# Reordering at the edges of the stages: input squares, first scores, and two weight loads in a decoder trunk on one core

## The diff under test

The token squares of both halves run back to back on ScalarE with the table of the square root loaded before them; the roots move between the input copies on VectorE; TensorE turns the sample rows before the second half and sums the second roots inside it, into bank 6 rather than 3. For the first pair VectorE copies the latent queries before the first maxima. For the later pairs the first scores stand behind two of the four groups of values. In the last pair two of the four own-weight loads go from ScalarE's queue to SyncE's, and the weights, sums and sample values of the sample tokens come one row tile later.

```diff
@@ -104,7 +104,7 @@
 LAST_PAIR = [(0, 0), (0, 1), (1, 0), (0, 2), (1, 1), (1, 2)]
 ADDS = [n - 2 if i in BY_PE else n - 1 for i, n in enumerate(NORMS)]
 ADD_BASE = [NC * sum(ADDS[:i]) for i in range(len(NORMS) + 1)]
-SS_BANKS = {0: (7, 3, 7), 1: (7, 3, 7), 2: (7, 3, 5), 3: (7, 5, 6), 4: (3, 4, 7), 5: (7, 3, 5), 6: (7, 3, 5)}
+SS_BANKS = {0: (7, 6, 7), 1: (7, 3, 7), 2: (7, 3, 5), 3: (7, 5, 6), 4: (3, 4, 7), 5: (7, 3, 5), 6: (7, 3, 5)}
 SS_AFTER = {(0, 2): KT, (1, 2): 3 * KT + KT, (4, 2): 9 * KT + QT}
 SAMPLE_NORM = {0: 0, 1: 1, 2: 2, 5: 3}
 
@@ -651,6 +651,9 @@
                     if r < PAIRS - 1:
                         pair_weights(r + 1, 0, 10)
 
+                sp.wait_ge(ol_ready, 2 * TB * PAIRS + 2)
+                for w in range(2, 4):
+                    sp.dma_start(wow[w][:], w_o[0].rearrange("(h p) (w m) -> p w h m", p=P, m=AW)[:, w]).then_inc(wow_loaded, 16)
                 sp.wait_ge(fill_out, PAIRS * NF + 1)
 
             def final():
@@ -939,7 +942,7 @@
 
                 act.wait_ge(rs_ready, NC * inst)
                 nc.scalar.activation(rt[:, 0:1], ones[:, 0:1], ACT.Sqrt).then_inc(table_ready, 1)
-                act.wait_ge(table_ready, BY_PE.index(inst) + 1)
+                act.wait_ge(table_ready, BY_PE.index(inst) + 2)
 
             def root(inst, c, scale):
 
@@ -1010,11 +1013,13 @@
                 act.wait_ge(rtok_ready, 1)
                 act.wait_ge(vec_ready, 2)
                 nc.scalar.activation(siluc[:].rearrange("p k n -> p n k"), cT, ACT.Silu).then_inc(siluc_ready, 1)
+                act.wait_ge(ident_ready, 1)
+                nc.scalar.activation(rt[:, 0:1], ones[:, 0:1], ACT.Sqrt).then_inc(table_ready, 1)
+                act.wait_ge(table_ready, 1)
                 token_squares(0)
+                token_squares(1)
                 act.wait_ge(mod_ready, 1)
-                model_highs(0, 0, 0, range(0, 4))
-                token_squares(1)
-                model_highs(0, 0, 0, range(4, KT))
+                model_highs(0, 0, 0)
                 model_highs(0, 0, 1)
                 act.wait_ge(ss_ready, NC)
                 forget(0, 0)
@@ -1362,7 +1367,7 @@
 
                 act.wait_ge(ol_ready, 2 * TB * PAIRS + 2)
                 act.dma_start(wuvw[:], w_uv[0].rearrange("(k p) h m -> p k (h m)", p=P)).then_inc(wuv_loaded, 16)
-                for w in range(4):
+                for w in range(2):
                     act.dma_start(wow[w][:], w_o[0].rearrange("(h p) (w m) -> p w h m", p=P, m=AW)[:, w]).then_inc(wow_loaded, 16)
                 ready = updated(G_FFN1 - KT)
                 for k in range(KT):
@@ -1479,21 +1484,23 @@
                 modulation(ADA_SHIFT_SCALE, 0, 0, 2 * KT, (0,))
                 for n in range(KT):
                     input_out(n)
-                roots(0)
+                    if n == 3:
+                        roots(0)
                 model_norm(0, 0, HI_MIX, 0, between=second_half)
 
             def input_out(n):
 
                 half, k = divmod(n, KT)
-                dve.wait_ge(xt_bank, n + 1)
+                dve.wait_ge(xt_bank, n + half + 1)
                 v.tensor_copy(xT[:, k, half * (T // 2):(half + 1) * (T // 2)], bank[n % 6]).then_inc(xt_dve, 1)
 
             def second_half(k):
 
+                if k == 0:
+                    dve.wait_ge(xt_bank, KT + 1)
+                    v.tensor_copy(xT[:, :, T:N], bank[6][:, 0:KT * NS].rearrange("p (k n) -> p k n", k=KT)).then_inc(xt_dve, 1)
                 input_out(KT + k)
-                if k == KT - 1:
-                    dve.wait_ge(xt_bank, 2 * KT + 1)
-                    v.tensor_copy(xT[:, :, T:N], bank[6][:, 0:KT * NS].rearrange("p (k n) -> p k n", k=KT)).then_inc(xt_dve, 1)
+                if k == 3:
                     roots(1)
 
             def roots(half):
@@ -2052,6 +2059,7 @@
 
                 g = r * PAIR_SLOTS + G_PAIR + 6
                 gate = mod[:, 1, 2 * KT:3 * KT, :]
+                late = 1 if r == PAIRS - 1 else 0
                 for m in range(KT):
                     for c in range(NC):
                         w = CW if c < NC - 1 else LASTP
@@ -2064,9 +2072,9 @@
                         page_sums(r, STEPS - 1)
                     elif m == 2:
                         weights_of(r)
-                    elif m == 3:
+                    elif m == 3 + late:
                         shares(r)
-                    elif m == 4:
+                    elif m == 4 + late:
                         contexts(r)
 
             def sample_outputs():
@@ -2100,8 +2108,8 @@
                 latent_weights(6)
                 values(0, 1)
                 latent_weights(7)
+                latent_queries()
                 first_maxima(0)
-                latent_queries()
                 values(0, 2)
                 values(0, 3)
                 dve.wait_ge(newmask_ready, 1)
@@ -2109,9 +2117,11 @@
                     queries(r)
                     if r > 0:
                         rotated(r)
+                        values(r, 0)
+                        values(r, 1)
                         first_maxima(r)
-                        for c in range(NC + 1):
-                            values(r, c)
+                        values(r, 2)
+                        values(r, 3)
                     attention(r)
                     outputs(r)
                 sample_outputs()
@@ -2308,14 +2318,13 @@
                 input_turned(0)
                 pe.wait_ge(rtok_ready, 2)
                 column_roots(0)
-                input_turned(1)
                 pe.wait_ge(mod_ready, 1)
+                pe.wait_ge(x_loaded[1], 64 + 16)
                 for k in range(KT):
                     ins = nc.tensor.transpose(bank[6][:, k * NS:(k + 1) * NS], xstok[:, k * P:(k + 1) * P], ident[0:NS, 0:NS])
                 ins.then_inc(xt_bank, 1)
+                input_turned(1)
                 pe.wait_ge(xt_dve, 2 * KT + 1)
-                pe.wait_ge(rtok_ready, 3)
-                column_roots(1)
 
             def input_turned(half):
 
@@ -2323,11 +2332,15 @@
                 for k in range(KT):
                     n = KT * half + k
                     if n >= 6:
-                        pe.wait_ge(xt_dve, n - 6 + 1)
+                        pe.wait_ge(xt_dve, n - 6 + (n - 6) // KT + 1)
                     for q in range(4):
                         ins = nc.tensor.transpose(bank[n % 6][:, q * P:(q + 1) * P],
                                                   xtok[:, 4 * half + q, k * P:(k + 1) * P], ident[:])
                     ins.then_inc(xt_bank, 1)
+                    if half == 1 and k == 4:
+                        pe.wait_ge(xt_dve, KT + 1)
+                        pe.wait_ge(rtok_ready, 3)
+                        column_roots(1)
 
             def column_roots(c):
 
@@ -2579,8 +2592,6 @@
                         between(step)
                         step += 1
 
-                if r > 0:
-                    first_scores(r)
                 pe.wait_ge(w_split, g + 5 + 1 + 2)
                 wv_h, wv_l = (w[1][:, 0:2 * CT, :].rearrange("p (k e) m -> p k (e m)", k=CT) for w in (whi, wlo))
                 for c in range(NC + 1):
@@ -2602,6 +2613,8 @@
                                 ins.then_inc(bank_ready[c], 1)
                         between(step)
                         step += 1
+                    if r > 0 and c == 1:
+                        first_scores(r)
 
                 pe.wait_ge(vx_ready, r + 1)
                 pe.sem_inc(bank_ready[NC - 1], 1)
@@ -2782,12 +2795,14 @@
 
             def outputs(r, between=lambda m: None):
                 g = r * PAIR_SLOTS + G_PAIR + 6
-                steps = (page_probs, page_values, lambda r, d: peaks(r), lambda r, d: weights(r), lambda r, d: page_totals(r))
+                late = 1 if r == PAIRS - 1 else 0
+                steps = {0: page_probs, 1: page_values, 2: lambda r, d: peaks(r), 3 + late: lambda r, d: weights(r),
+                         4 + late: lambda r, d: page_totals(r)}
                 for m in range(KT):
                     for c in range(NC):
                         part(g + m, m % 2, c, 2, hh[:, O0:O0 + 2, :], hl[:, O0:O0 + 2, :],
                              lambda c: pe.wait_ge(ol_ready, (r + 1) * (2 * TB) + 2), w=CW if c < NC - 1 else LASTP)
-                    if m < len(steps):
+                    if m in steps:
                         steps[m](r, STEPS - 1)
                     between(m)
 
@@ -2885,7 +2900,7 @@
                     projections(r + 1)
                 r = PAIRS - 1
                 attention(r)
-                outputs(r, lambda m: sample_values() if m == 5 else None)
+                outputs(r, lambda m: sample_values() if m == 6 else None)
 
             def final():
                 for c in range(2):
```

## What the kernel has to compute

```python
for l in range(2):
    mp, ms = adaln_mod(c_prompt, w_ada[l], b_ada[l]), adaln_mod(c_sample, w_ada[l], b_ada[l])
    hp = modulate(xp, norm_mix[l], mp[0], mp[1])      # rmsnorm(x) * g * (1 + scale) + shift
    hs = modulate(xs, norm_mix[l], ms[0], ms[1])
    if l == 0:   # short convolution and HGRN2 recurrence, one input and one output projection
        yp, ys = even_mixer(hp, ...), even_mixer(hs, ...)
    else:        # latent attention, 8 heads, over a paged cache for the samples
        q_lat, q_rope, ckv, kr = mla_project(h, pos, w_dqkv, q_norm, w_uq, kv_norm, w_uk)
        s = (einsum(q_lat, ckv) + einsum(q_rope, kr)) * MLA_SCALE
        ctx = einsum(softmax(s), ckv)
        y = (ctx @ w_uv).reshape(N, T, 8 * 128) @ w_o
    x = x + gate * y
    x = x + gate2 * ((silu(h2 @ w_gate) * (h2 @ w_up)) @ w_down)   # h2 = modulate(x, norm_ffn[l], ...)
y = rmsnorm(x, norm_final)
```

## The kernel as it stood

| | before |
|---|---|
| measured, median of three | 3054.14 us |
| the profiled execution itself | 3049.79 us |
| span of its trace | 3047.7 us |
| granted TensorE clock, mean | 0.983 |
| TensorE busy | 2950.5 us (97%) |
| VectorE busy | 1040.8 us (34%) |
| GpSimd busy | 1034.8 us (34%) |
| ScalarE busy | 630.2 us (21%) |
| chain that ended last: TensorE | 92% |

### Its profile

How to read it: one execution, slowest core, us unless ns; L and a number is a source line. 1 busy time by engine, 2 the same in 40 slices (tenths; PEclk the granted TensorE clock), 3 DMA queues, 4 the chain that set the end, 5 groups by cost and what they waited for, 6 DMA issues and landing times.

```text
span 3047.7 us, 55996 instructions
## 1 busy us (share of the span) xinstructions
PE 2950.5 (97%) x20989; PEld 2662.3 (87%) x20989; DVE 1040.8 (34%) x2212; ACT 630.2 (21%) x1425; POOL 1034.8 (34%) x1060
## 2 busy tenths in 40 slices
PE   6999999999999999999999999999989999999999
PEld 4899998879999999999885766768579999999999
DVE  4767867230010110202445545454551110111103
ACT  5121222141101101011533232232342001001014
POOL 3000002353333333345643332333254433343344
PEclk8999999999999999999989999999999999999999
DMA  7311111553234211111123213131331111111112
GB/s 251 98 43 43 42 44 43 182 149 115 72 104 124 67 50 43 54 41 49 58 81 93 84 56 104 44 101 50 88 118 42 40 50 48 42 49 41 56 37 81
DMA packets 310711, 226.84 MB, mean 74 GB/s; under 512 B 19204, under 2 KB 298615, under 8 KB 310151
## 3 DMA queue, kind: packets, MB, share of 16 engines
q1 hardware_dynamic: 292626, 204.14, 22.1%
q10 hardware_dynamic: 9716, 11.98, 1.2%
q0 software_dynamic: 8192, 8.40, 1.0%
HBM read 212.30 MB, written 12.17 MB: 74 GB/s over the span
## 4 chain that ended last, share of the span: by engine, by line
PE 92%; ACT 2%; DVE 2%; POOL 2%; issue 1%; DMA 1%; SPq 0%; ACTq 0%; POOLq 0%; PEldq 0%; DVEq 0%
PE bank L2160 24%; PE bank L2162 23%; PE bank L2161 23%; PE bank L2723 3%; PE bank L2645 2%; PE bank L2722 2%; PE bank L2666 2%; PE bank L2756 2%; PE bank L2279 1%; PE bank L2425 1%; PE bank L2687 1%; PE bank L2397 1%; PE bank L2746 1%; POOL hl L728 1%; PE bank L2442 1%
## 5 line engine op out<-in xcount | busy, mean ns | idle before, releaser
L2160 PE MATMUL bank<-hh,whi 128*128 128x344 f32 (+1 forms) x3468 | 1143.4, 330 | 34.9 <-POOL hl L728 13.1
L2161 PE MATMUL bank<-hl,whi 128*128 128x344 f32 (+1 forms) x3468 | 1117.0, 322 | 0.0
L2162 PE MATMUL bank<-hh,wlo 128*128 128x344 f32 (+1 forms) x3468 | 1116.8, 322 | 0.0
L2160 PEld LDWEIGHTS bank<-hh,whi 128*128 128x128 f32 x3468 | 658.1, 190 | 75.6 <-issue 26.9
L2161 PEld LDWEIGHTS bank<-hl,whi 128*128 128x128 f32 x3468 | 658.6, 190 | 2.6 <-issue 1.2
L2162 PEld LDWEIGHTS bank<-hh,wlo 128*128 128x128 f32 x3468 | 658.5, 190 | 0.6
L697 POOL CAST whi<-wst 128x1024 fp32r<-128x1024 f32 (+4 forms) x222 | 181.0, 815 | 1029.4 <-PE bank L2162 714.6
L699 POOL TENSOR_TENSOR wlo<-wst,whi 128x1024 fp32r<-128x1024 f32 (+4 forms) x222 | 400.5, 1804 | 17.8
L1820 DVE TENSOR_TENSOR atmp<-sil,bank 128x344 f32<-128x344 f32 x132 | 67.6, 512 | 938.5 <-PE bank L2162 924.5
L2160 PE MATMUL bank<-ahi,whi 128*128 128x344 f32 x1056 | 338.7, 321 | 0.0
L2161 PE MATMUL bank<-alo,whi 128*128 128x344 f32 x1056 | 337.4, 320 | 0.0
(11 more groups left out here) (336 smaller groups left out, 2997.9 us busy)
## 6 DMA issues: line engine op xcount, KB each, us to landing
wst<-in_w_gu SPq DMA_DIRECT2D x88, 512.0 KB
adaw<-in_w_ada SPq DMA_DIRECT2D x40, 1024.0 KB, 5.4
pk<-in_cache_ckv SPq DMA_DIRECT2D x256, 128.0 KB, 2.4
wst<-in_w_in_even SPq DMA_DIRECT2D x28, 512.0 KB
wst<-in_w_down SPq DMA_DIRECT2D x32, 384.0 KB
wst<-in_w_down SPq DMA_DIRECT2D x32, 320.0 KB
adae<-in_w_ada SPq DMA_DIRECT2D x4, 2048.0 KB, 16.1
pr<-in_cache_krope POOLq DMA_DIRECT2D x256, 32.0 KB, 2.1
```

The lines of the kernel that those rows point to most:

```text
L2160: mm(out, wh_, xh_, start=start, stop=False)
L2161: mm(out, wh_, xl_, start=False, stop=False)
L2162: return mm(out, wl_, xh_, start=False, stop=stop)
```

## On the chip

Change in run time: -0.46%.

The changed kernel took 3036.78 us, median of six runs (3033.96 to 3039.89). The kernel before, run beside it, took 3052.08 us, and 3049.94 us in a longer series of 33 runs. The ratio is 0.9954 with a 95% interval from 0.9942 to 0.9966, written [0.9942, 0.9966] from here on: 14.0 us less, with an interval from 10.4 to 17.7 us. The medians differ by 15.3 us against the runs beside it and by 13.2 us against the longer series. The forecast was 3044.3 us, with a range from 3038.5 to 3049.5. The time fell as forecast, by more than the 9.8 us of the sum, and it lies 1.7 us under the range.

What follows compares the result with a forecast made beforehand. TensorE, busy for 97% of the span, was taken to set the time, so only its waits counted. Gains of 4.5 + 1.3 + 0 + 4 = 9.8 us took 3054.1 to 3044.3 us, range 3038.5 to 3049.5.

Steps and rivals of the forecast that it cites:

- the sum: Whole kernel: gains of 4.5 (setup), 1.3 (first pair), 0 (later pairs) and 4 us (last pair's outputs), together 9.8 us.
- The setup: Before the mixer: second roots ready near 46 us, mixer starts near 51 instead of 55.6 us; 4.5 us gained.
- The first pair: TensorE's 3.10 us wait on VectorE's value copies loses the latent queries' copies (about 1.4 us); 1.3 us gained.
- The later pairs: Waits of 1.7 us each on the last copy of the values stay; 0 expected, at most 0.3 us each.
- The last pair: Last pair's outputs: TensorE's 5.1 us wait for the exponential goes, with half-clock matmuls behind it; 4 us kept.
- some 7 us on TensorE: Last pair's outputs: the removed exponential wait plus matmuls at half clock behind it, before keeping only 4 us.
- the deduction: Last pair's outputs: some 7 us cut to 4 because GpSimd binds and moved loads stand before the FFN weights.
- the strongest way to a slower kernel: Moved loads, some 9 us of issue, delay first FFN weights; later pairs lose softmax cover; near 3061 us; slower 0.03.

## Looking back

### Why the prediction had the right direction and too small a gain

**The main cause.** The change gains because TensorE, which is busy for 97% of the span, waits less at three places, and because it then runs fewer matmuls at half clock, 1.2 of 2.4 GHz: of the 13.1 us between the two spans, 8.5 us are less idle time and 4.6 us are the same matmuls in less time. The largest share is in the last pair's outputs. There TensorE waited 5.1 us for an exponential which ScalarE could not begin, because it was issuing weight loads. With two of the four loads moved to SyncE's queue and the steps that use the exponential (weights, sums and sample values of the sample tokens) one row tile later, and nothing else changed, the kernel took 3044.27 us against 3049.94 us (ratio 0.9982 [0.9973, 0.9991], 5.5 us less). The setup's part alone gave 4.6 us (ratio 0.9985 [0.9976, 0.9994]). The two together are 10.1 of the 14.0 us of the whole change; their intervals, 2.7 to 8.2 us and 1.8 to 7.3 us, leave it open which of them is the larger.

**The setup: the size right, the path not.** The forecast said 4.5 us, from the second half's squares moved ahead of ScalarE's other work, with the mixer starting near 51 us behind a last copy of VectorE that would come 1 us earlier; alone it measured 4.6 us. That the number came out is luck, as two errors cancelled. The squares were said to start at about 37.7 us; they started at 40.74 us, since a DMA of the sample rows landed only then. TensorE waited for their roots in the middle of turning the second half, so VectorE's last copy ended 1.8 us later than before and not 1 us earlier, and the mixer began at 53.4 us. On the other side the trace before had the earliest mixer of five kernels with the old setup, 55.6 us, where their mean is 57.85 us.

**The first pair: the wait right, the time not resolved.** The forecast said that VectorE's copies of the latent queries would leave TensorE's wait of 3.1 us, and that 1.3 us would be gained. With that swap alone the wait was 1.8 us. The stretch around it took 25.7 us in each of three traces that have the swap and 26.9 to 28.5 us in five that do not; the difference of 1.2 us at the least is the wait. The two old traces with 28.4 and 28.5 us had the clock at 1.2 GHz for 6.8 us behind the wait, all others for 3.4 us. The time itself (ratio 0.9999 [0.9990, 1.0008]) can't show a gain of this size.

**The later pairs: forecast 0, and nothing seen.** The forecast said that the last values still end with TensorE's last matmul and that the softmax behind them stays at the same moment. The three waits stayed at 1.7 us in every kernel. With only the first scores moved behind two groups of values the ratio was 0.9993 [0.9984, 1.0002], and the whole change without that move took 3036.13 us, beside 3036.78 us with it. An effect of some 2 us, either way, stays open.

**The last pair: the step that failed.** The forecast counted "some 7 us on TensorE", of which it kept 4 us, since GpSimd's squares and first weight splits would bind and the moved loads would stand before the FFN's weights. By both measures this term was too small, by 1.2 to 1.5 us. With only this part of the change the gain was 5.5 us. Over the traces the stretch of the last outputs took 38.1 us in the mean of four kernels without the part and 32.9 us in three with it, 5.2 us less, of which 4.4 us are idle time of TensorE and 0.8 us its clock. The interval of the time, 2.7 to 8.2 us, holds the 4 us as well, so what the runs refute outright is a reason for the deduction and not its size. The forecast's way to a slower kernel priced the moved loads at some 9 us of issue on the new queue, from the durations that they had on ScalarE. The timeline of the changed kernel, SyncE's issues (start, duration):

```profile
2235.58 0.39 SPq L483 DMA_DIRECT2D wst<-in_w_o  x1
2236.02 1.07 SPq L656 DMA_DIRECT2D wow<-in_w_o  x2
2240.80 0.41 SPq L483 DMA_DIRECT2D wst<-in_w_gu  x1
```

The two issues took 1.07 us, and the FFN's first weights were issued 22.5 us after the first output matmul, against 25.4 us before. So the moved loads did not stand in the FFN's way, and the strongest way to a slower kernel, that they delay it by more than the wait was worth, did not come about.

**Where the rest of the last pair's relief went.** ScalarE's part of the timeline before (line 1366 issues the own weights, 879 squares, 1324 is the exponential):

```profile
2229.98 0.49 ACTq L1366 DMA_DIRECT2D wow<-in_w_o  x1
...
2230.50 8.94 ACTq L1366 DMA_DIRECT2D wow<-in_w_o  x3
```

```profile
2239.49 1.25 ACT L879 ACTIVATE accl<-xT 128x344 f32<-128x344 f32 x3 [9.21 <-issue]
...
2246.32 0.29 ACT L1324 ACTIVATE spare<-spare 2x128 f32<-2x128 f32 x1
```

And of the changed kernel, with GpSimd's split that came between:

```profile
2219.69 0.49 ACTq L1371 DMA_DIRECT2D wow<-in_w_o  x1
2220.21 0.61 ACTq L1371 DMA_DIRECT2D wow<-in_w_o  x1
2220.86 0.87 ACT L882 ACTIVATE accl<-xT 128x344 f32<-128x344 f32 x2 [0.87 <-DVE xT L2068]
...
2232.68 0.49 ACT L882 ACTIVATE sq<-xT 128x336 f32<-128x336 f32 x1 [3.65 <-POOL accl L723]
2233.07 0.29 ACT L1329 ACTIVATE spare<-spare 2x128 f32<-2x128 f32 x1
```

```profile
2230.51 0.40 POOL L700 CAST whi<-wst 128x256 fp32r<-128x256 f32 x1 [2.06 <-DMA wst<-in_w_o]
```

Counted from the first output matmul (2228.61 us before, 2218.32 us after), the squares begin 8.3 us earlier (10.9 and 2.5 us), but the exponential only 3.0 us earlier (17.7 and 14.8 us). The squares now run ahead into GpSimd, which adds them up and waits 2.06 us for a projection weight. That is why, with only the two loads moved, 1.9 us of the wait of 5.1 us stayed, and why the steps had to come later as well. The forecast named GpSimd as what would bind next, and it does; but with both edits TensorE's idle time in this stretch was only 0.4 to 1.0 us, against 5.1 to 5.2 us in the four kernels without them.

**The clock's share was left vague.** The forecast put matmuls at half clock behind the wait of 5.1 us into its 7 us, some 2 us of them, and did not say how much of the 4 us that it kept they are. Four traces with the old outputs show how far this term moves by itself: the same instructions took 36.4 us in two and 39.8 us in two others, with a granted clock of 1.00 (2.4 GHz) against 0.71 at their end. With both edits the stretch took 31.4 to 33.8 us. Mean against mean this is 5.2 us, while the traces before and after alone would say 2.6 us. The Trainium skill, "TensorE: Matmul & The Clock Gate", section "What's actually happening", says that the gate's phase is independent of the kernel, so that the moment of a transition varies from run to run. The sample queries' stretch, the same instructions in all kernels, agrees: it took 36.0 to 39.0 us in eight traces, with 13.7 to 20.5 us of it at 1.2 GHz.

**The starting point.** The forecast subtracted its sum from 3054.1 us, a median of three runs. Over 33 runs the kernel before takes 3049.94 us, with single runs from 3041.7 to 3054.66 us, and 3049.93 us over 17 others. So 4.2 of the 7.5 us between forecast and result come from the starting point, and 3.4 us from the gain itself, 13.2 us from that base against 9.8 us. Either alone would have left the result inside the range, which went down to 3038.5 us. Of the 3.4 us, the last pair's outputs give some 1.2 us by the traces and the first pair and the later pairs some 0.5 us each, which is no more than these stages scatter; the stages together give 12.0 us, and where the last 1.2 us come from stays open.

### What to carry to other kernels

An engine that computes and also issues transfers can be held up when several large ones stand in a row: look at what its first computation behind them releases, put some on another queue, and see whether the relief stops at the next engine, as it did here at GpSimd; then move the consumer back as well. Price a moved issue by what the new queue holds at that moment, not by its duration on the old one. Where idle stretches cross the tensor engine's clock gate, one trace of each kernel misleads, here by up to 3.4 us in a stage; compare a stage over several traces, stages that were not changed among them.

### What the runs showed of the hardware

- Transfers of 1 MB issued in a row by ScalarE: the four own-weight loads, behind one other of 1 MB, took 0.49, 0.61, 3.79 and 4.49 us to issue. With only two of them the issues took the same 0.49 and 0.61 us; the other two on SyncE's queue, some 16 us later, took 1.07 us together. While ScalarE's last two issues lasted, SyncE issued two loads of 128 KB in 0.46 and 0.42 us. Rows of before:

```profile
2231.13 3.79 ACTq L1366 DMA_DIRECT2D wow<-in_w_o  x1
...
2234.95 4.49 ACTq L1366 DMA_DIRECT2D wow<-in_w_o  x1
```

```profile
2233.15 0.46 SPq L483 DMA_DIRECT2D wst<-in_w_o  x1
...
2236.17 0.42 SPq L483 DMA_DIRECT2D wst<-in_w_o  x1
```

- So the long issues went with what ScalarE had issued just before. That its queue was full is the likely reason and is not shown, as the loads on the two queues differ in size. The Trainium skill, "DMA: Bandwidth & Descriptors", section "Rules for kernel authors", says that spreading DMAs over issuing engines gives no bandwidth and only saves issue time. This case agrees with the second half (ScalarE has its first square 8.3 us earlier), and nothing here tested the first.
- The clock also fell where TensorE was counted busy throughout but its matmuls were small. The stretch from 2238.30 to 2252.10 us of the changed kernel holds the 32 matmuls of 8 columns for the sample values. Its matmul row, then the windows ahead of it and of itself (us, then busy time of TensorE, its weight loads, VectorE, ScalarE and GpSimd, then TensorE's granted clock, DMA share and GB/s):

```profile
2242.61 4.75 PE L2815 MATMUL bank<-ctxs,wuvw 128*128 128x8 f32 x32
```

```profile
2228.30:2238.30 10.00, 9.04 (x56) 8.47 (x55) 6.53 (x13) 3.23 (x8) 7.78 (x12) 1.00 0.41 127
2238.30:2252.10 13.80, 13.80 (x83) 13.80 (x82) 3.90 (x9) 6.13 (x12) 13.14 (x15) 0.75 0.71 210
```

- The granted clock there is 0.75 of 2.4 GHz, that is half of the stretch at 1.2 GHz. In the whole change without the move of the later pairs' scores the same work had 0.85 and took 11.4 instead of 13.8 us. In six of the eight traces the clock fell while these matmuls ran or right behind them, in the other two it did not; that their size is the reason is not shown.
